# Half-bank chunk matrices and powers, reordered lists, and POOL work moved at the seams of a two-layer RWKV-7 / attention trunk

### Which function is being tuned?

```python
def step(S, inp):                        # RWKV-7, per head, 64x64 state
    r_t, d_t, k_t, v_t, a_t, b_t = inp
    sa = einsum('bhij,bhj->bhi', S, a_t)
    S = S * d_t[:, :, None, :] + sa[..., None] * b_t[:, :, None, :] + v_t[..., None] * k_t[:, :, None, :]
    return S, einsum('bhij,bhj->bhi', S, r_t)
...
for l in range(2):
    h = rms_norm(x, norm_g[l, 0])
    h = rwkv7_time_mix(h, ...) if l == 0 else swa_sink_attention(h, k_sh, v_sh, ...)
    x = x + rms_norm(h, norm_g[l, 1])
    h = conv_ffn(rms_norm(x, norm_g[l, 2]), w_up[l], conv_w[l], conv_b[l], w_down[l])
    x = x + rms_norm(h, norm_g[l, 3])    # the last norm of l = 1 ends the program
    if l == 0: k_sh, v_sh = shared_kv(x, kv_g, w_kv)
```

### What does the change do?

In the recurrence loop the 128x1024 work on `AB` is done in two halves `z`, one PSUM bank each: `matrices_b`, `matrices_k` and `power` on PE, and the instructions of DVE and ACT that empty them. The list of every engine in a slot is put in a new order. At the start the low-rank weights `la`, `lb` move out of the area of x (five buffers `tok` are divided instead), so that POOL makes them before x is consumed, and four small loads go behind. At the output projection POOL normalises two of the four token groups ahead of the FFN instead of three, and the rest inside the first 15 steps of it; squares and norms of the later groups use other buffers and banks. Between the first FFN and attention, and at the end, the last down projection is done one half of its tokens after the other, and part of `att_scaled`, keys and values come some steps later. The last norm is divided: five channel blocks of eight go POOL then DVE as before, three are done by DVE alone (`last`).

```diff
-        def matrices_b(u):
+        def matrices_b(u, z):
...
-            for n in range(8):
+            for n in range(4 * z, 4 * z + 4):
                 for h in range(2):
                     ins = e.matmul(AB[hs[h], n * 128:(n + 1) * 128], b[hs[h], CS[n]], r[hs[h], n, :, :], start=True, stop=True)
             ins.then_inc(p_ab, 1)
...
+            for m in range(4):
+                n = 4 * z + m
                 for h in range(2):
                     if s < 5:
+                        e.matmul(AB[hs[h], z * 512 + m * 64:z * 512 + (m + 1) * 64], XT[hs[h], n, :], X[hs[h], n, :], start=True, stop=True)
+                    ins = e.matmul(AB[hs[h], z * 512 + 256 + m * 64:z * 512 + 256 + (m + 1) * 64], X[hs[h], n, :], XT[hs[h], n, :], start=True, stop=True)
...
# PE, one slot
+            if b: matrices_b(u, 0)
             if a: logits(v)
-            if b: matrices_b(u)
+            if b: matrices_n(u)
+            if b: matrices_b(u, 1)
             if u >= 3: variance(u - 3)
             if a: key(v, 0)
             if ch: step_w(s)
...
+            if b: power(u, 1, 0)
+            if a: receptance(v, 1)
             if ch: step_s(s)
-            if b: power(u, 1)
+            if b: power(u, 1, 1)
             if u >= 3: output_scale(u - 3)
+            if b: power(u, 2, 0)
             if a: receptance(v, 2)
             if ch: step_w(s + 1)
+            if b: inverse(u, 2)
+            if b: power(u, 2, 1)
+            if ch: step_y(s)
+            if ch: step_u(s + 1)
+            if a: gate(v)
             if a: receptance(v, 3)
...
             if a: value(v, 0)
+            if ch: step_s(s + 2)
             if a: value(v, 1)
             if a: value(v, 2)
-            if b: power(u, 5)
-            if ch: step_s(s + 2)
+            if a: value(v, 3)
+            if a: bonus(v)
+            if b: power(u, 5, 0)
             if b: inverse(u, 5)
-            if a: value(v, 3)
+            if a: value_tokens(v)
+            if ch: step_w(s + 3)
+            if b: power(u, 5, 1)
...
# ACT
+        def powers(u, s, z):
+            w.wait_ge(p_X, 10 * u + 2 * s - 1 + z)
             w.wait_ge(p_T, 5 * u + max(s - 2, 0))
+            lo, x = (0, 0) if s < 5 else (256, 1)
+            e.activation(XX[s % 2][:, x:, 4 * z:4 * z + 4, :], AB[:, z * 512 + lo:(z + 1) * 512].rearrange("p (x n s) -> p x n s", n=4, s=64),
+                         AF.Copy).then_inc(a_X, 1)
...
# POOL, one slot
-            if b: one(u)
             if u >= 3: variance(u - 3)
             if u + 2 < NU: weights(u + 2)
-            if u == NU - 1: out_weights()
+            if a: chunk_decay(v)
+            if b: one(u)
             if ch: step_s(s)
             if a: products(v)
-            if u >= 3: output(u - 3)
             if ch: step_s(s + 1)
             if ch: step_s(s + 2)
+            if u >= 3: output(u - 3)
             if ch: step_s(s + 3)
-            if a: chunk_decay(v)
...
# PE, the last down projection of an FFN
+            if hf == 1 and oc == 7:
+                for g in range(2):
+                    for kk in range(22):
+                        if g == 1 and kk == 12: down_stat(l, hf, 6)
+                        if g == 1 and kk == 18: down_stat(l, hf, 7, 0, 1)
+                        ins = e.matmul(down_bank(hf, oc, g), wdn[oc % 2][:, kk, :], G[:, kk, g * 512:(g + 1) * 512],
+                                       start=kk == 0, stop=kk == 21)
+                    ins.then_inc(p_d7 if g == 0 else p_dn, 1)
+                return
...
# DVE, the last norm
+        def last(g, oc):
+            w.wait_ge(a_dr, 6 + g + 1)
+            e.scalar_tensor_tensor(O(1, oc, g), O(1, oc, g), k.pcol(7, oc), r[g], ALU.mult, ALU.mult).then_inc(v_lo, 1)
+            w.wait_ge(v_lo, 3 * g + oc - 4)
+            e.tensor_tensor(X(2 + g, oc), X(2 + g, oc), O(1, oc, g), ALU.add).then_inc(v_ly, 1)
...
         for g in range(2):
-            for oc in range(8):
+            last(g, 5)
+            update(1, 1, g, 0)
+            last(g, 6)
+            for oc in range(1, 3):
                 update(1, 1, g, oc)
+            last(g, 7)
+            for oc in range(3, 5):
+                update(1, 1, g, oc)
...
# POOL, into the first FFN
                     if n + 5 < 44: up_load(l, hf, n + 5)
-                    if hf == 0 and n < 2:
+                    if l == 0 and hf == 0 and n < 7: z_norm(2, n + 1)
+                    if l == 0 and hf == 0 and 7 <= n < 15: z_norm(3, n - 7)
+                    if l == 1 and hf == 0 and n < 2:
                         for oc in range(4):
-                            if l == 0:
-                                z_norm(3, 4 * n + oc)
-                            else:
-                                out_norm(3, 4 * n + oc)
+                            out_norm(3, 4 * n + oc)
...
         for n in range(5):
             up_load(0, 0, n)
-        for tg in range(3):
+        for tg in range(2):
             for oc in range(8):
                 z_norm(tg, oc)
+        w.wait_ge(v_fh, 16)
+        z_norm(2, 0)
```

More of the change, by code:

```diff
@@ L150, in rwkv @@
     A = lambda n, dt: k.walloc(n, dt, OFF_H)
-    la = A(8 * 288, BF16).rearrange("p (k f) -> p k f", k=8)
-    lb = A(8 * 288, BF16).rearrange("p (k f) -> p k f", k=8)
+    tok = [A(1536, BF16).rearrange("p (x n i) -> p x n i", x=3, n=8) for _ in range(3)]
     wd2a2 = A(1024, BF16)
@@ L178, in rwkv @@
     A = lambda n, dt: k.walloc(n, dt, ASZ)
-    tok = [A(1536, BF16).rearrange("p (x n i) -> p x n i", x=3, n=8) for _ in range(5)]
+    la = A(8 * 288, BF16).rearrange("p (k f) -> p k f", k=8)
+    lb = A(8 * 288, BF16).rearrange("p (k f) -> p k f", k=8)
+    tok += [A(1536, BF16).rearrange("p (x n i) -> p x n i", x=3, n=8) for _ in range(2)]
+    at_raw = k.wtop
     ab = [A(1024, BF16).rearrange("p (n t) -> p n t", n=8) for _ in range(4)]
@@ L374, in matrices_b, with matrices_n @@
             ins.then_inc(p_ab, 1)
+        def matrices_n(u):
+            b, r = bt[u % 2], ar[u % 5]
+            w.wait_ge(v_bt, u + 1)
+            w.wait_ge(g_A, u + 1)
+            w.wait_ge(v_T, 5 * u)
             for n in range(8):
@@ L378, in matrices_b, with matrices_k @@
             ins.then_inc(p_mn, 1)
-        def matrices_k(u):
+        def matrices_k(u, z):
             w.wait_ge(g_kt, u + 1)
-            w.wait_ge(v_ab, u + 1)
-            for n in range(8):
+            w.wait_ge(v_ab, 2 * u + z + 1)
+            for n in range(4 * z, 4 * z + 4):
                 for h in range(2):
@@ L386, in matrices_k, with power @@
             ins.then_inc(p_ak, 1)
-        def power(u, s):
+        def power(u, s, z):
             if s == 1:
-                w.wait_ge(v_ak, u + 1)
+                w.wait_ge(v_ak, 2 * u + z + 1)
                 w.wait_ge(v_mn, u + 1)
@@ L394, in power @@
             else:
-                w.wait_ge(a_X, 5 * u + s - 1)
+                w.wait_ge(a_X, 10 * u + 2 * s - 3 + z)
                 X, XT = XX[(s - 1) % 2][:, 0], XX[(s - 1) % 2][:, 1]
-            for n in range(8):
+            for m in range(4):
+                n = 4 * z + m
                 for h in range(2):
                     if s < 5:
-                        e.matmul(AB[hs[h], n * 64:(n + 1) * 64], XT[hs[h], n, :], X[hs[h], n, :], start=True, stop=True)
-                    ins = e.matmul(AB[hs[h], 512 + n * 64:512 + (n + 1) * 64], X[hs[h], n, :], XT[hs[h], n, :], start=True, stop=True)
+                        e.matmul(AB[hs[h], z * 512 + m * 64:z * 512 + (m + 1) * 64], XT[hs[h], n, :], X[hs[h], n, :], start=True, stop=True)
+                    ins = e.matmul(AB[hs[h], z * 512 + 256 + m * 64:z * 512 + 256 + (m + 1) * 64], X[hs[h], n, :], XT[hs[h], n, :], start=True, stop=True)
             ins.then_inc(p_X, 1)
         def inverse(u, s):
-            w.wait_ge(a_X, 5 * u + s - 1)
+            w.wait_ge(a_X, 10 * u + 2 * s - 2)
             w.wait_ge(v_mn, u + 1)
@@ L492, in pe @@
             if a: key(v, 2)
-            if b: matrices_k(u)
+            if b: matrices_k(u, 0)
             if a: key(v, 3)
             if a: receptance(v, 0)
-            if a: receptance(v, 1)
+            if b: matrices_k(u, 1)
             if ch: step_u(s)
             if a: key_norm(v)
+            if b: power(u, 1, 0)
+            if a: receptance(v, 1)
             if ch: step_s(s)
-            if b: power(u, 1)
+            if b: power(u, 1, 1)
             if u >= 3: output_scale(u - 3)
+            if b: power(u, 2, 0)
             if a: receptance(v, 2)
             if ch: step_w(s + 1)
-            if a: receptance(v, 3)
[L505 to L510, removed]
+            if b: inverse(u, 2)
[3 more added lines that the diff above has]
+            if a: gate(v)
+            if a: receptance(v, 3)
+            if b: power(u, 3, 0)
+            if ch: step_s(s + 1)
+            if b: power(u, 3, 1)
+            if b: inverse(u, 3)
             if a: key_scale(v)
-            if b: inverse(u, 3)
-            if ch: step_s(s + 1)
-            if b: power(u, 4)
+            if b: power(u, 4, 0)
```

(86 more changed lines are left out.)

73 lines of the change are left out of this document (32 added, 41 removed).

### Where does the old version spend its time?

One profiled execution on the slowest core, in us unless ns is written; L12 is line 12 of the kernel. 1 busy time (PEld: TensorE's weight loads), 2 busy tenths in 40 slices (PEclk: granted clock), 3 DMA queues, 4 the chain that ended last, 5 costly groups with the idle time before them and its releaser, 6 DMA issues.

```text
span 2477.9 us, 61676 instructions; the slowest of 8 cores (2455.0 to 2477.9 us)
## 1 busy us (share of the span) xinstructions
PE 2014.6 (81%) x23587; PEld 1081.7 (44%) x23840; DVE 1548.6 (62%) x2247; ACT 1128.2 (46%) x1754; POOL 1045.0 (42%) x1052
## 2 busy tenths in 40 slices
PE   4577677767777777497999999968888799999993
PEld 1345455545554455343444444434444344444441
DVE  5565766676567566259781695277767587439824
ACT  4355455545554555164641455224546455234411
POOL 3334354534543545346440573170433354228514
PEclk7798899988998898598999999989999899999997
DMA  6121021201211111142444456310001044446542
GB/s 176 33 41 28 15 42 28 41 15 29 41 28 27 29 28 24 35 149 51 77 71 71 73 95 140 68 30 6 1 1 18 14 77 69 73 74 128 88 81 80
DMA packets 48111, 136.15 MB, mean 55 GB/s; under 512 B 8112, under 2 KB 8112, under 8 KB 46544
## 3 DMA queue, kind: packets, MB, share of 16 engines
q0 software_dynamic: 38320, 99.76, 23.9%
q1 hardware_dynamic: 9504, 32.43, 3.8%
HBM read 223.53 MB, written 8.39 MB: 94 GB/s over the span
## 4 chain that ended last, share of the span: by engine, by line
PE 44%; DVE 5%; issue 3%; ACT 3%; DMA 1%; POOL 1%; DVEq 0%; ACTq 0%; POOLq 0%
PE pp L1116 20%; PE pp L1130 12%; PE pp L1213 2%; PE pp L1278 2%; PE pp L1193 2%; ACT arena L1429 1%; PE pp L1247 1%; DVE arena L1578 1%; DVE arena L1545 1%; DMA arena<-w_down 1%; PE pp L1233 1%; DVE arena L1600 1%; DVE arena L1584 1%; DVE arena L1552 1%; PE pp L1164 1%
## 5 line engine op out<-in xcount | busy, mean ns | idle before, releaser
L1116 PE MATMUL pp<-arena 128*128 128x512 bf16 x2761 | 609.8, 380 | 19.0 <-DVE arena L1545 10.9
L1116 PEld LDWEIGHTS pp<-arena 128*128 128x128 bf16 x2816 | 275.0, 98 | 352.3 <-issue 25.9
L1750 POOL TENSOR_TENSOR arena<-arena 128x1024 bf16<-128x1024 f32 x88 | 221.3, 2514 | 243.9 <-DVE arena L1556 124.6
L1374 ACT ACTIVATE arena<-pp,par_sb 128x1024 f32<-128x1024 f32 x176 | 211.3, 1202 | 235.1 <-PE pp L1116 228.7
L1130 PE MATMUL pp<-arena 128*128 128x512 bf16 x1380 | 310.3, 382 | 7.3 <-DMA arena<-w_down 5.7
L1552 DVE SCALAR_TENSOR_TENSOR arena<-pp,par_sb,arena 128x1023 f32<-128x1023 f32 x176 | 225.1, 1279 | 102.9 <-ACT arena L1374 102.3
L265 PE MATMUL pp<-arena 128*128 128x512 bf16 x674 | 215.2, 438 | 65.1 <-DVE arena L694 33.6
L1554 DVE SCALAR_TENSOR_TENSOR arena<-pp,par_sb,arena 128x1022 f32<-128x1022 f32 x176 | 225.5, 1281 | 18.7 <-DVE arena L1552 0.5
L1130 PEld LDWEIGHTS pp<-arena 128*128 128x128 bf16 x1408 | 138.2, 98 | 175.4 <-issue 12.1
L894 POOL TENSOR_TENSOR arena<-arena 128x128 f32<-128x128 f32 x128 | 53.5, 418 | 355.2 <-DVE arena L778 355.1
L1573 DVE COPY arena<-pp 128x512 f32<-128x512 f32 x64 | 41.2, 686 | 254.3 <-PE pp L1130 254.3
(11 more groups left out here) (230 smaller groups left out, 4176.9 us busy)
## 6 DMA issues: line engine op xcount, KB each, us to landing
arena<-w_up POOLq DMA_DIRECT2D x176, 256.0 KB, 4.8
arena<-w_rkv POOLq DMA_DIRECT2D x32, 768.0 KB, 7.8
arena<-w_down POOLq DMA_DIRECT2D x32, 704.0 KB, 6.4
arena<-x SPq DMA_DIRECT2D x8, 2048.0 KB, 21.8
y<-arena SPq DMA_DIRECT2D x32, 256.0 KB, 3.2
arena<-w_q SPq DMA_DIRECT2D x16, 256.0 KB, 3.9
arena<-w_o_rwkv POOLq DMA_DIRECT2D x1, 2048.0 KB, 13.9
arena<-w_kv SPq DMA_DIRECT2D x8, 256.0 KB, 5.0
```

What stands on the lines that cost most here:

```text
L1116: ins = e.matmul(pair(hf, n)[:, g * 512:(g + 1) * 512], wup[slot(n)][:, kk, :], hF[hf][:, kk, g * 512:(g + 1) * 512], start=kk == 0, stop= ...
L1374: e.activation(cv[n % 4], pair(hf, n), AF.Identity, bias=cb(l, ch), scale=cw(l, 2, ch)).then_inc(a_cv, 1)
L1750: e.tensor_tensor(G[:, i, :], cv[b], cv[b + 1], ALU.mult).then_inc(g_G, 1)
```

### What were the times without the change?

| what | value |
| --- | --- |
| median of three runs | 2471.5 us |
| profiled execution, its own time / its span | 2479.39 / 2477.9 us (core 4) |
| busy: PE, DVE, ACT, POOL | 2014.6, 1548.6, 1128.2, 1045.0 us |
| 520 to 740 us (recurrence loop, 220 us): PE, DVE, ACT, POOL busy; TensorE clock | 161.87, 136.87, 117.71, 105.54 us; 0.89 |
| 1080 to 1240 us (first FFN, its start, 160 us): PE, DVE, POOL busy | 145.34, 128.01, 91.21 us |
| 1240 to 1400 us (first FFN, further on, 160 us): PE, DVE, POOL busy | 155.74, 82.36, 45.83 us |
| 1600 to 1680 us (FFN to attention, 80 us): PE busy; clock | 55.53 us; 0.87 |
| 2420 to 2478 us (end, 58 us): PE, DVE, POOL busy | 19.00, 28.26, 25.83 us |
| ACT empties AB (L605), 128x1024 / 128x512 (L607) | 1022 / 598 ns |
| DVE empties AB with a mask (L754), 128x1024; 128x512 (L756) | 1212; 675 ns |

### Did it help?

The kernel now needs 1.3% more time.

The changed kernel took 2508.1 us, the median of five runs, against 2473.6 us for the kernel before: a ratio of 1.0133, with a 95% interval of 1.0117 to 1.0148. It is slower by 33 us where 53 us less were forecast. The figures of the profiled executions are 2508.11 us (span 2506.6 us, core 7) after and 2479.39 us (span 2477.9 us, core 4) before.

What follows compares the result with a forecast made beforehand. The loop was taken to be bounded by PE's list with its short waits, mostly state-chain links. Gains of 28 (loop) + 9 (end) + 7 (into attention) + 5 (first FFN) + 4 (start) = 53 us gave 2418 us, range 2372 to 2458.

Steps and rivals of the forecast that it cites:

- the loop's term: Recurrence loop: a third off PE's 30 us of waits per 220 us, 35 to 40 us over 32 units, discounted to 28 us.
- The discount: Recurrence loop: the expected gain of 35 to 40 us was lowered to 28 us because new waits will arise.
- The sentence for the other side: Recurrence loop: 2 us of new waits per unit, 64 us, eat the seams' 25 us; about 2510 us; slower had 0.12.
- the seams: Stages around the loop: surer gains of 9 us at the end, 7 into attention, 5 at first FFN, 4 at start.
- A slower and an equal time: Whole kernel: the chances given to results other than faster, 0.12 for slower and 0.04 for the same.
- The halves bring little by themselves: Recurrence loop: splitting costs ACT 598 ns twice for 1022 once, DVE 675 twice for 1212, off the path; it frees the order.
- the start: Before the loop: PE waits 11.4 us for POOL's low-rank weights; 4 us to be gained.
- Into attention: First FFN to attention: PE waits 12.9 and 9.8 us; splitting the down projection and delaying half the scaling gives perhaps 7 us.
- At the first FFN: Start of the first FFN: PE idle 15 of 160 us against 4 further on; spreading the norms gives 5 us.
- At the end: Last norm: sixteen alternating POOL and DVE steps, about 1.66 us each; three blocks on DVE and earlier tokens give 9 us.
- The first half of the last tokens: Last norm: this half was to be ready some 4 us earlier, as part of the 9 us gain there.

### Why was the prediction wrong?

**The cause.** The changed kernel is 33 us slower (1.33%) because its new lists put instructions that do not need DVE's scan of the decays behind the scan, or behind instructions that wait for it, on three engines that go through their lists in order. On ACT, the decay exponentials went ahead of the square of the key, and PE waited 62.5 us for that square, 2.0 us in each of 31 slots. On POOL, a 0.18 us copy of an exponential went ahead of the first term of the inverse. On DVE, a 0.68 us mask went behind the scan. Of the three, PE waits in the changed kernel itself only for the square; the other two came to the front when the exponentials were put back: then PE waited 21.8 us in 500 us for the first term of the inverse, and 17.6 us for the masks behind the scan. With these three back and all else kept, halves and new order included, the kernel took 2472.3 us, 0.5% under the kernel before in place of 1.33% over it. The first move done alone in the kernel before made it 0.7% slower.

The Trainium skill says in "PSUM — Partial Sum Buffer", section "Engine vs sequencer instructions", that the queues of ScalarE, VectorE and GpSimdE are strict FIFO. The trace agrees: ACT stood idle for 1.53 us before an exponential, while the last key product, for which the square behind it waits, had ended at least 0.6 us before the exponential started.

**The step that failed** is the loop's term: a third off the 30 us that PE waits for ACT and DVE in 220 us, about 35 to 40 us over the loop, discounted to 28 us gained. It counted how old waits would fall and guessed the new ones. The old ones fell: at the three links of the state chain by about 9 us in 220 us, near the 10 us assumed. But PE's waits for ACT and DVE as a whole rose from 31 to 38 us in 220 us (one wait that comes once in eight units left aside), with 15.5 us for the square of the key. The discount was a guess where the diff could be read: it shows the exponentials going ahead of the square, and the trace before shows DVE idle 1.24 us in front of the scan for ACT's rates, so what the scan releases is among the latest data of a slot. Instead of gaining 28 us, the new start and loop cost 1.9%, about 47 us: that is the distance from the kernel that has only the stages behind the loop new (0.9941 of the kernel before). Nor do 28 us appear once the three items are put back: a slot then takes 28.56 us against 28.25 us with the old lists, and in 500 us PE's waits at the state chain are 11.6 us shorter, but its idle time ahead of the products of the inverse has grown from 4.9 to 29.6 us.

The sentence for the other side, new waits of 2 us a slot in a fixed list and 2510 us, names what happened (2508.1 us), without saying where the wait would come. That its time fits so well is partly luck: it took 64 us lost in the loop and 25 us gained at the seams, and measured were about 47 and 15 us, two errors that cancel in part. A slower and an equal time together had been given 16%.

**The halves bring little by themselves.** That was right. With the halves and the new start, but the old order of the lists, the kernel took 0.9975 of the kernel before, against 0.9941 with only the stages behind the loop new: no gain, and at most a small loss. The Trainium skill advises in "Perfetto Trace Analysis", section "Optimizing Scalar/DVE Operations", that breaking up instructions may let work be completed sooner where ScalarE or VectorE are not saturated but cause bubbles on other engines. Here PE waited only 1.2 us in 220 us for the whole-bank copies before the first product of a power, so there was hardly a bubble to close.

**The lower clock was not in the forecast.** The mean granted clock in the loop (320 to 820 us) fell from 0.91 to 0.86, so more of the products ran at the lower of the levels of 1.2 and 2.4 GHz, and by busy time 0.9 of the 1.6 us lost per slot are this. It goes with the waits: one list move on ACT in the kernel before, with the same products, brought 0.88, and the three moves undone, which leave PE's list as it was, brought the clock back to 0.90 and PE's busy time from 23.0 to 22.0 us a slot. So in this loop a wait of PE cost more than its length. Each of these figures is of one profiled execution, and no run changes the clock alone.

**The seams** were forecast at 25 us, 4 of them at the start. The stages behind the loop gave 15 us when they alone were new (9 to 20 us by the interval); the stages of the two traces add up to 8 us. Into attention 7 us were expected, and the stages from the first key product to the last down product became 6.4 us shorter. At the first FFN 5 us were expected: the first FFN product came 4.5 us sooner, but the FFN became 8.5 us longer, a loss of 4.0 us for the two stages together. Fifteen updates of x stand among DVE's conv work now, where there were eight, and PE waited for conv results 11.9 us in eight waits; how much of the 8.5 us is due to them was not isolated.

The start was forecast 4 us shorter and came out equal (first scan at 77.4 against 77.5 us). POOL was through with the low-rank weights 3.4 us sooner (49.4 against 52.8 us), but the four small loads that the change put behind this work now hold PE. Its first product with these weights waited 11.4 us for POOL before and started at 53.1 us; now it waits for the last of the loads and starts at 57.0 us:

```profile
PE pp L282 <- DMA arena<-g: 16.2, 1, 16.2
```

At the end 9 us were expected and 5.6 us came: the norm began 0.7 us sooner behind the last product, was 1.8 us shorter itself, and 3.0 us came between its last update and the end of the stores. The first half of the last tokens was to be ready 4 us earlier. It was not, again for a list: ACT squares both halves and only then takes the root of the first.

```profile
2467.70 0.63 ACT L1430 ACTIVATE arena<-arena 128x512 bf16<-128x512 f32 x1 [3.96 <-DVE arena L1618]
2473.09 0.63 ACT L1430 ACTIVATE arena<-arena 128x512 bf16<-128x512 f32 x1 [4.77 <-DVE arena L1618]
2473.74 1.28 ACT L1437 ACT_TABLE_LOAD   x1
```

ACT (start us, us, instruction, idle time before it) stood 4.77 us between the squares of the two halves. The norm began 4.4 us behind the last product, where it had begun 5.1 us behind it.

### What carries over to other kernels?

In a fixed list per engine, look up for each item that is moved what it waits for, and then what stands behind it and does not: an item that waits for the latest value of a slot belongs behind all that can go without it, on every engine that has such an item. A move on one engine that makes a value late must be followed to the lists that read it, as the copy on POOL shows (putting back ACT's move alone gained nothing: the kernel took 2.0% more than the kernel before, 1.4 to 2.6% by the interval, where the changed kernel took 1.33% more). A wait that is removed can also come back at the next product: with the late items put back, the waits that the new order took from the state chain stood at the inverse. And a forecast of a new order is worth little as a share of the old waits; each engine's list has to be walked with the times of the trace.

### What did the runs show of the hardware?

In the last norm, where DVE and POOL both work on 128x512 float32 in SBUF, DVE's operations took more than twice as long while POOL multiplied: 1.6 to 1.9 us each, and 0.69 to 0.75 us once POOL was done, at 2492.9 us (0.74 us for the last one of the kernel before). From the changed kernel (start us, us, instruction):

```profile
2476.59 16.26 POOL L1807 TENSOR_TENSOR arena<-arena 128x512 f32<-128x512 f32 x10 [23.88 <-ACT arena L1439]
```

```profile
2488.32 1.74 DVE L1683 SCALAR_TENSOR_TENSOR arena<-arena,par_sb 128x512 f32<-128x512 f32 x1
...
2493.99 0.74 DVE L1683 SCALAR_TENSOR_TENSOR arena<-arena,par_sb 128x512 f32<-128x512 f32 x1
```

POOL's multiplications took 1.6 us each there in both kernels, against a median of 1.29 us over all 64 of the kernel before. It fits that giving DVE three blocks of eight shortened the norm itself by only about 2 us, from 27.0 to 25.2 us. The Trainium skill, "SBUF — State Buffer", section "Who interferes with whom", tells of a port pair that the two share, by an exclusive lock, where a DVE instruction has two inputs in SBUF; these times fit that, and no run here isolates it.
